# Moving weight sums to accumulating DMAs, splitting the norm squares, and reordering DVE in a decoder layer

## The chip, the cores and the metric

The kernel runs on one core of a Trainium2 chip. The metric is the device time of one execution in microseconds (us). Three runs of the kernel before took 1430.89, 1434.49 and 1436.74 us; the median is 1434.49 us.

## The reference

One decoder layer for a prompt of 1024 tokens and 64 sample tokens (8 sequences of 8), all in float32:

```python
h = rmsnorm(x, g_mix) * (1.0 + scale1) + shift1
proj = h @ w_in                                  # pooling input, query, key/value latent, rotary key
...                                              # pooling mixer, and latent attention over a paged cache
x = x + gate1 * (concat([pool_out, attn_out]) @ w_out)       # out-projection, 1024 x 1024
h2 = rmsnorm(x, g_mlp) * (1.0 + scale2) + shift2
x = x + gate2 * (square(relu(h2 @ w_up)) @ w_down)           # 1024 -> 4096 -> 1024
y = rmsnorm(x, g_final)
```

The change lies in the last four lines: the out-projection, the norm behind it, the MLP and the last norm.

## The kernel before, in words

Everything from the out-projection on is a chain of nine stages of the same form. Stage 0 is the out-projection; stages 1, 3, 5 and 7 are each a quarter of the up-projection, stages 2, 4, 6 and 8 the matching quarter of the down-projection. In a stage a 1024 x 1024 weight block multiplies the activations of 1088 tokens.

The block product is done with seven products instead of eight (Strassen's scheme in Winograd's form): the weight block is cut into quarters A11, A12, A21, A22 (512 x 512), the activations into four (`b11` to `b22`, 512 rows x 544 tokens). A product is called M1 to M7. `ADDED` says which sum of quarters is its weight: M2 takes A12, M1 A11, M4 A22, M7 A11+A21, M5 A21+A22, M6 A21+A22+A11, M3 all four. Signs are taken care of in the activations and in how the result is added. M1, M2 and M3 take an activation quarter as it stands; M5 and M7 a difference of two in `t_tmp`; M6 takes `b12 - b22 - b11` and M4 continues from it, both in `t2_sum` (four pieces, one per k). The order of the products (`ORDERS`) is M2, M1, M6, M7, M4, M5, M3 in stages 1 to 7 (`EARLY`) and M5, M3, M1, M6, M7, M4, M2 in stages 0 and 8 (`LATE`).

One product is a phase of four steps, one per 128 rows of the contraction, k = 0 to 3. So a stage has 28 steps, and all have 252, numbered j. `place(j)` gives the stage w, the position of the phase in it, k, and the product m. In a step TensorE multiplies a 128 x 512 piece of the weight with a 128 x 544 piece of the activations, into 8 units of 128 x 272 (2 halves p, 4 units i), one per PSUM bank. Each unit takes three matmuls (`products`), since each operand is split into a high part and a rest, both float32r: w_hi x_hi, w_hi x_lo, w_lo x_hi. That makes 24 matmuls per step, all recorded on line 1350.

The engines work ahead of TensorE in rings of four buffers:

- ScalarE makes x_hi and w_hi (`high(j)`, lines 1805 and 1782), when TensorE has finished step j - 4.
- DVE makes the activation difference for step j + 1 (`x_sum`) and then x_lo of step j (`x_low`, line 2418). In odd stages it also makes w_lo (line 2421).
- POOL makes w_lo in the even stages (`w_low`, line 786).
- At the end of a phase its 8 units are taken out of PSUM before TensorE may open the same bank in the next phase (`unit_kept`). In even stages DVE does that (`residual`, line 2437: gate, and add to `xT`); in odd stages ScalarE does it for the products that write first and DVE for M1, M5 and M3 (`added`, line 2447). DVE does this in `kept(phase)`, which stands in its order in front of x_low of the last step of the next phase (j % 4 == 3).

DVE's whole order is the loop over j at lines 2511 to 2537, ScalarE's the one at 1879 to 1912, POOL's the one at 823 to 851, and SP's the loads at 632 to 666. An engine goes through its own list strictly in order, and a wait holds up what comes behind it.

Weight pieces. Six buffers of 1 MB (`quarters`, buffers 0 to 5) hold 512 x 512 quarters. `W_BUFFERS` says which product uses which buffer, `PARTS` which quarters are summed there. From stage 1 on SP loads the first quarter of a sum (`load_weights`) and POOL adds the others to it by accumulating DMAs (`add_weights`, line 779), each of which waits for the landing of the one before. In stage 0 four quarters are loaded to buffers 0 to 3 instead, and POOL adds them with 16 tensor additions (`w_sum`, lines 761 to 770): M5's sum in buffer 5, M3's in buffer 4, M7's in buffer 2. These stand in POOL's order between the w_lo, one step ahead.

The norms. Behind stage 0 the sum of squares of x over 1024 rows is needed. ScalarE squares a quarter of `xT` (4 row tiles x 544 tokens) at a time (`squares`, line 1839; after steps 19, 23, 30 and 31, and 243 and 247 in stage 8). `add_squares` on DVE adds the 8 row tiles of a half down to one in three additions (lines 2483 to 2485), at j = 25, 33 and 249. TensorE sums over the partitions (`total`, line 1376, ahead of steps 24 and 32; `tile_totals`, line 1423, ahead of step 248); the first of these also waits until all units of the phase before are out of their banks. ScalarE takes the root (`root`, lines 1846 and 1847, after steps 27 and 35), DVE the reciprocal (`inverse`) and scales (`scale_h`, line 2495), ScalarE adds the shift (`shift`, line 1854), and only then can stage 1 split the piece. At j = 35 DVE does x_low, `inverse(1)`, the samples' scaling, four `scale_h` and the difference for step 36; M6 of stage 1 is steps 36 to 39.

Of the kernel before, what the change touches and what calls it, by code (L numbers as in the profile page):

```python
# [90 lines left out]
W_SUMMED = [('M5', 'M3', 'M7')] + [()] * (STAGES - 1)  # L91
# [3 lines left out]
W_BUFFERS = [{'M5': 5, 'M3': 4, 'M6': 5, 'M1': 2, 'M7': 2, 'M4': 1, 'M2': 3}]  # L95
W_BUFFERS += [{'M2': 0, 'M1': 2, 'M6': 5 - w % 2, 'M7': 2, 'M4': 1, 'M5': 3, 'M3': 5 - w % 2} for w in range(1, STAGES - 1)]
W_BUFFERS += [{'M5': 0, 'M3': 5, 'M1': 2, 'M6': 0, 'M7': 2, 'M4': 1, 'M2': 3}]
# [3 lines left out]
PARTS[0] = [('A21',), ('A22',), ('A11',), ('A12',), (), ()]  # L101
# [27 lines left out]
W_SUMS = [sum(place(i)[3] in W_SUMMED[place(i)[0]] for i in range(j + 1)) for j in range(STAGES * STEPS)]  # L129
# [3 lines left out]
POOL_LOWS = [sum(place(i)[0] % 2 == 0 for i in range(j + 1)) for j in range(STAGES * STEPS)]  # L133
# [63 lines left out]
def build(nc, x_p, x_s, cache_lat, cache_kr, state, table, c_p, c_s, w_mod, b_mod, g_mix, w_in, g_q, w_uq,  # L197
# [282 lines left out]
    def wait_low(eng, j):  # L480

        if place(j)[0] % 2:
            eng.wait_ge(sem("w_low_dve"), DVE_LOWS[j])
        else:
            eng.wait_ge(sem("w_low"), POOL_LOWS[j])

    def wait_weights(eng, w, m):

        b = W_BUFFERS[w][m]
        if w == 0 or len(ADDED[m]) == 1:  # L490
# [12 lines left out]
    def _(sp):  # L503
# [135 lines left out]
        load_weights(0, 2)  # L639
        sp.wait_ge(sem("pv5"), NPAIR * NB)  # L640
# [845 lines left out]
    def _(act):  # L1486
# [392 lines left out]
        for j in range(4, STAGES * STEPS):  # L1879
# [21 lines left out]
            if j == 27:  # L1901
                root(0)
# [751 lines left out]
```

## Time and profile before

| what | value |
|---|---|
| median of three runs | 1434.49 us |
| the profiled execution | 1428.54 us |
| its span, first to last instruction | 1426.7 us |
| mean granted TensorE clock | 0.969 |
| TensorE matmul busy | 1322.5 us, 93% |
| DVE busy | 995.4 us, 70% |
| ScalarE busy | 676.2 us, 47% |
| POOL busy | 404.6 us, 28% |

The nine stages take the span from about 569 us to its end. Matmuls are pipelined, so one of 290 ns starts every 125 ns and a busy TensorE need not be at its peak. Times in the views count from the span's start. In the timeline and the list of waits, the number in brackets or behind the arrow is how long the engine stood idle before the instruction, with what ended that. Idle time of an engine that TensorE does not wait for costs nothing.

### The profile page before, as it was taken

What the parts mean: (1) busy time and instruction counts of PE and PEld (TensorE: products, weight loads), DVE (VectorE), ACT (ScalarE), POOL (GpSimd) and SP (SyncE); (2) the same over time, 40 slices, a digit from 0 to 9 for tenths busy, and PEclk for the clock granted to TensorE, in tenths of its full rate; (3) what the DMA queues carried; (4) which work ended last, traced back from release to release, by engine and by line L of the source; (5) the groups of instructions that cost most, each with busy time, mean ns of one, the idle gap of its engine ahead of it and who ended that gap; (6) DMA issues with size and microseconds to landing.
All of it is one profiled execution on the core that took longest, in us unless ns stands there. A gap on an engine that the chain in (4) does not pass through costs nothing. (4 is left out here: it accounts for less than half of the span.)

```text
span 1426.7 us, 29277 instructions
## 1 busy us (share of the span) xinstructions
PE 1322.5 (93%) x11700; PEld 1199.6 (84%) x11700; DVE 995.4 (70%) x1747; ACT 676.2 (47%) x1371; POOL 404.6 (28%) x331
## 2 busy tenths in 40 slices
PE   5999989999989999887869999999999999999977
PEld 4899876666666776787869999999999999999977
DVE  4846756655657765498975796758877497867884
ACT  5521555555413224333657434664346733566354
POOL 0032043222312213663010551115411264113440
PEclk9999999999969999998989999999999999999998
DMA  9712233334656763434263562927538274592104
GB/s 349 270 52 62 89 110 124 115 100 146 200 222 220 255 224 139 182 99 109 50 147 107 103 143 81 180 87 137 131 89 178 90 141 117 109 208 48 31 1 126
DMA packets 91777, 191.53 MB, mean 134 GB/s; under 512 B 14295, under 2 KB 21411, under 8 KB 87411
## 3 DMA queue, kind: packets, MB, share of 16 engines
q0 software_dynamic: 27408, 80.75, 24.9%
q1 hardware_dynamic: 63009, 108.84, 22.7%
q8 instruction: 94, 1.54, 0.4%
q10 hardware_dynamic: 1226, 0.08, 0.1%
q14 instruction: 40, 0.33, 0.1%
HBM read 173.62 MB, written 13.79 MB: 131 GB/s over the span
## 5 line engine op out<-in xcount | busy, mean ns | idle before, releaser
L1350 PE MATMUL psa<-x_hi,w_hi 128*128 128x272 f32 x2016 | 589.4, 292 | 39.8 <-DVE xT L2437 18.8
L1350 PE MATMUL psa<-x_hi,w_lo 128*128 128x272 f32 x2016 | 585.6, 290 | 0.0
L1350 PE MATMUL psa<-x_lo,w_hi 128*128 128x272 f32 x2016 | 584.7, 290 | 0.0
L1350 PEld LDWEIGHTS psa<-x_hi,w_hi 128*128 128x128 f32 x2016 | 385.6, 191 | 44.3 <-issue 25.6
L1350 PEld LDWEIGHTS psa<-x_hi,w_lo 128*128 128x128 f32 x2016 | 384.8, 191 | 0.0
L1350 PEld LDWEIGHTS psa<-x_lo,w_hi 128*128 128x128 f32 x2016 | 384.4, 191 | 0.2
L786 POOL TENSOR_TENSOR w_lo<-quarter,w_hi 128x512 fp32r<-128x512 f32 x140 | 206.9, 1479 | 315.8 <-ACT w_hi L1782 315.8
L1782 ACT ACTIVATE w_hi<-quarter 128x512 fp32r<-128x512 f32 x252 | 156.4, 621 | 5.5 <-POOL quarter L768 5.5
L2437 DVE SCALAR_TENSOR_TENSOR xT<-psa,modT,xT 128x272 f32<-128x272 f32 (+1 forms) x280 | 116.9, 470 | 0.0
L1805 ACT ACTIVATE x_hi<-t_sum 128x544 fp32r<-128x544 f32 x72 | 47.6, 661 | 116.1 <-PE psa L1350 68.6
L1805 ACT ACTIVATE x_hi<-t_tmp 128x544 fp32r<-128x544 f32 x71 | 47.1, 663 | 107.8 <-PE psa L1350 97.9
L2418 DVE TENSOR_TENSOR x_lo<-t_tmp,x_hi 128x544 fp32r<-128x544 f32 x71 | 60.9, 858 | 41.2 <-ACT x_hi L1805 40.6
L793 POOL TENSOR_SCALAR prob<-prob,rden 128x128 f32<-128x128 f32 (+3 forms) x64 | 47.6, 745 | 129.7 <-DVE rden L2232 129.3
L2418 DVE TENSOR_TENSOR x_lo<-t_sum,x_hi 128x544 fp32r<-128x544 f32 x72 | 67.9, 943 | 21.5 <-ACT x_hi L1805 21.5
L2418 DVE TENSOR_TENSOR x_lo<-g_all,x_hi 128x544 fp32r<-128x544 f32 x48 | 37.9, 791 | 63.0 <-ACT x_hi L1805 63.0
L1690 ACT ACTIVATE prob<-psa,nmx 128x128 f32<-128x128 f32 (+3 forms) x64 | 47.3, 739 | 69.9 <-DVE nmx L2249 69.3
L2421 DVE TENSOR_TENSOR w_lo<-quarter,w_hi 128x512 fp32r<-128x512 f32 x112 | 76.5, 683 | 0.0
L779 POOL DMA_DIRECT2D quarter<-in_w_up x20 | 25.9, 1392 | 168.6 <-DVE w_lo L2421 168.6
L2249 DVE TENSOR_REDUCE nmx<-psa 128x1 f32<-128x128 f32 (+3 forms) x64 | 48.1, 753 | 31.9 <-PE psa L1110 31.6
L2418 DVE TENSOR_TENSOR x_lo<-h_all,x_hi 128x544 fp32r<-128x544 f32 x48 | 34.7, 723 | 45.9 <-ACT x_hi L1805 45.9
L1805 ACT ACTIVATE x_hi<-h_all 128x544 fp32r<-128x544 f32 x48 | 31.8, 662 | 59.4 <-PE psa L1350 58.8
L1314 PE MATMUL psa<-page,pT 128*64 128x256 f32 x512 | 59.0, 383 | 0.0
(327 smaller groups left out, 2286.1 us busy)
## 6 DMA issues: line engine op xcount, KB each, us to landing
quarter<-in_w_down POOLq DMA_DIRECT2D x21, 1024.0 KB, 8.7
quarter<-in_w_up SPq DMA_DIRECT2D x20, 1024.0 KB, 5.3
quarter<-in_w_up POOLq DMA_DIRECT2D x20, 1024.0 KB, 9.3
quarter<-in_w_down SPq DMA_DIRECT2D x20, 1024.0 KB, 5.1
wmod<-in_w_mod SPq DMA_DIRECT2D x8, 2048.0 KB, 8.2
wm<-in_w_mod SPq DMA_DIRECT2D x4, 2048.0 KB, 19.5
x_scr<-xT SPq DMA_DIRECT2D x1, 4352.0 KB, 19.9
xT<-x_scr SPq DMA_DIRECT2D x4, 1088.0 KB, 7.6
```

What stands on the lines that cost most here:

```text
L779: g.dma_start(quarters[b][:, :, :], w_part(w, PARTS[w][b][n]), accum_op=ALU.add).then_inc(sem(f"added_in{b}"), 16)
L786: g.tensor_tensor(w_lo[j % 4][:, :], w_piece(j), w_hi[j % 4][:, :].bitcast(F32), ALU.subtract).then_inc(sem("w_low"), 1)
L793: g.tensor_scalar(prob[:, i % 3, :n], prob[:, i % 3, :n], rden[:, i % 4:i % 4 + 1], 1.0, ALU.mult, ALU.mult)\
L1314: mm = pe.matmul(bank(2)[64 * h:64 * h + 64, 0:C], pT[:, j % 2, t, h, :], page_buf[PAGE_SLOTS[NPAIR * b + j]][:, 4 * h + t, :], start=(j = ...
L1350: mm = pe.matmul(tail_bank(p, i)[:, 0:HB], a[:, i * P:i * P + P], x[:, HB * p:HB * p + HB], start=(m in OPENS and k == 0 and q == 0), stop ...
L1690: act.activation(prob[:, i % 3, 0:n], psa[:, 2048 + 1024 * (i % 2):2048 + 1024 * (i % 2) + n], ACT.Exp, bias=nmx[:, i % 4:i % 4 + 1], accu ...
L1782: act.activation(w_hi[j % 4][:, :], w_piece(j), ACT.Copy).then_inc(sem("w_high"), 1)
L1805: act.activation(x_hi[j % 4][:, :], x_piece(j), ACT.Copy).then_inc(sem("x_high"), 1)
L2249: v.reduce_max(nmx[:, i % 4:i % 4 + 1], psa[:, 2048 + 1024 * (i % 2):2048 + 1024 * (i % 2) + n], axis=AX_X, negate=True)\
L2418: tt(x_lo[j % 4][:, :], x_piece(j), x_hi[j % 4][:, :].bitcast(F32), ALU.subtract).then_inc(sem("x_low"), 1)
L2421: tt(w_lo[j % 4][:, :], w_piece(j), w_hi[j % 4][:, :].bitcast(F32), ALU.subtract).then_inc(sem("w_low_dve"), 1)
L2437: v.scalar_tensor_tensor(out=xT[:, c, c0:c0 + N], in0=out[:, 0:N], scalar=modT[:, gate, 0:1], in1=xT[:, c, c0:c0 + N], op0=ALU.mult, op1=A ...
```

## The change

- Stage 0's weight sums are made as in the other stages. Buffers are those of stage 8 (M5 and M6 in buffer 0, M3 in 5, M1 and M7 in 2). SP loads five quarters, the fifth (A21 to buffer 5) when pair 26 of the attention is done; POOL issues six accumulating DMAs: A22 to buffer 0, A22 and A11 to buffer 5 before its first w_lo, A12 to buffer 5 after the w_lo of step 1, A11 to buffer 0 after M5, A21 to buffer 2 after M1. The 16 additions and their semaphore are gone.
- w_lo of stage 1 is made by POOL; DVE makes it only in stages 3, 5 and 7 (`LOW_ON_DVE`).
- POOL's later accumulations are issued at the ends of phases: two of them three steps later (after the fourth and sixth phase), the second quarter of M5 after M6 instead of during it. SP's loads for stage 1 follow the new buffers; those for later stages keep their places.
- `add_squares` works on a quarter: two additions (2 x 544 and 544 columns), and a third for the second quarter of a half. They stand at j = 20, 24, 28, 32, 244 and 248, after x_low. On ScalarE the third square moves from after step 30 to after step 27, ahead of `root(0)`.
- In stages 2 to 8 the subtraction `b12 - b22` of M6 is made in M1's steps (`t_begun`, after x_low), and `x_sum` of M6 does only the second one.
- `kept(8)` (M1 of stage 1) moves from j = 39 to j = 37, ahead of that step's `scale_h`, `x_sum` and `x_low`. At j = 35 two `scale_h` come before the samples' scaling; the other six follow in pairs at j = 36, 37 and 38 instead of two more at once and pairs at 36 and 37.
- Some semaphores are shared under other names.

```diff
-W_SUMMED = [('M5', 'M3', 'M7')] + [()] * (STAGES - 1)
+W_BUFFERS = [{'M2': 0, 'M1': 2, 'M6': 5 - w % 2, 'M7': 2, 'M4': 1, 'M5': 3, 'M3': 5 - w % 2} for w in range(STAGES)]
+W_BUFFERS[0] = W_BUFFERS[-1] = {'M5': 0, 'M3': 5, 'M1': 2, 'M6': 0, 'M7': 2, 'M4': 1, 'M2': 3}
-PARTS[0] = [('A21',), ('A22',), ('A11',), ('A12',), (), ()]
+LOW_ON_DVE = (3, 5, 7)
+SQUARED = ((0, 0), (1, 0), (1, 1), (0, 1), (0, 1), (1, 1))
...
+        sp.wait_ge(sem("pv5"), 26)
+        load_weights(0, 5)
         sp.wait_ge(sem("pv5"), NPAIR * NB)
         load_weights(0, 3)
...
-        w_sum(0)
+        add_weights(0, 0, 1)
+        add_weights(0, 5, 1)
+        add_weights(0, 5, 2)
         for j in range(STAGES * STEPS):
-            if j + 1 < STAGES * STEPS:
-                w_sum(j + 1)
-            if place(j)[0] % 2 == 0:
+            w, pos, k, m = place(j)
+            if w not in LOW_ON_DVE:
                 w_low(j)
+            if j == 1:
+                add_weights(0, 5, 3)
+            if k < 3:
+                continue
+            if m == 'M1':
+                wait_low(g, j)
+                add_weights(w, 2, 1)
+            if ORDERS[w] is LATE and m == 'M5':
+                wait_low(g, j)
+                add_weights(w, 0, 2)
+            if ORDERS[w] is EARLY and m == 'M6':
+                wait_low(g, j)
+                add_weights(w, 5 - w % 2, 3)
+                add_weights(w, 3, 1)
...
+            if pos == 3 and w < STAGES - 1:
+                add_weights(w + 1, 4 + w % 2, 1)
+            if pos == 5 and w < STAGES - 1:
+                add_weights(w + 1, 4 + w % 2, 2)
...
             if j == 27:
+                squares(1, 1, 8 * 6, 1)
                 root(0)
-            if j == 30:
-                squares(1, 1, 8 * 6, 1)
...
             elif m == 'M6':
-                chain(tt(t2, b12, b22, ALU.subtract))
+                if w < 2:
+                    chain(tt(t2, b12, b22, ALU.subtract))
+                else:
+                    v.wait_ge(sem("t_begun"), BEFORE["t_begun"] + 4 * (w - 2) + k + 1)
                 s = tt(t2, t2, b11, ALU.subtract)
...
+        def t_begun(j):
+            w, pos, k, m = place(j)
+            if w < 2 or m != 'M1':
+                return
+            if w % 2 == 0:
+                v.wait_ge(sem("g_done"), BEFORE["g_done"] + 16 * (w // 2 - 1) + G_DONE[0, 1] + k + 1)
+            v.wait_ge(sem("x_low"), j)
+            tt(t2_sum[:, k, :], x_quarter(w, 0, 1, k), x_quarter(w, 1, 1, k), ALU.subtract).then_inc(sem("t_begun"), 1)
...
         def add_squares(n):
+            row_half, half = SQUARED[n]
+            s = h_all[:, 4 * row_half:4 * row_half + 4, HT * half:HT * half + HT]
+            v.wait_ge(sem("n_sq"), n + 1)
             chain(tt(s[:, 0:2, :], s[:, 0:2, :], s[:, 2:4, :], ALU.add))
+            if n % 2 == 0:
+                tt(s[:, 0, :], s[:, 0, :], s[:, 1, :], ALU.add)
+            else:
+                chain(tt(s[:, 0, :], s[:, 0, :], s[:, 1, :], ALU.add))
+                rows = h_all[:, :, HT * half:HT * half + HT]
+                tt(rows[:, 0, :], rows[:, 0, :], rows[:, 4, :], ALU.add).then_inc(sem("n_sum"), 1)
...
-            if j % 4 == 3:
+            if j % 4 == 3 and j != 39:
                 kept(phase)
-            if j in (25, 33, 249):
-                add_squares({25: 0, 33: 1, 249: 2}[j])
+            if j == 37:
+                kept(8)
             if j == 35:
                 x_low(35)
                 inverse(1)
+                scale_h(1, 4)
+                scale_h(1, 0)
                 sample_scale(v, chain, h_all[:, :, TP:T], xT[:, :, TP:T], rr[:, TP - HT:HT], A2, M_SH2).then_inc(sem("h_samples"), 1)
-                for c in (4, 0, 5, 1):
-                    scale_h(1, c)
                 x_sum(36)
                 continue
-            if j in (36, 37):
-                scale_h(1, j - 30)
-                scale_h(1, j - 34)
+            if j in (36, 37, 38):
+                scale_h(1, j - 31)
+                scale_h(1, j - 35)
             if j + 1 < STAGES * STEPS:
                 x_sum(j + 1)
             x_low(j)
+            t_begun(j)
+            if j in (20, 24, 28, 32, 244, 248):
+                add_squares((20, 24, 28, 32, 244, 248).index(j))
```

## Rows read from the trace of the kernel before

**Rows 1.** The page's busy times: us, share of the span, instructions, by engine.

```profile
PE 1322.5 (93%) x11700; PEld 1199.6 (84%) x11700; DVE 995.4 (70%) x1747; ACT 676.2 (47%) x1371; POOL 404.6 (28%) x331
```

**Rows 2.** List of TensorE's waits: us in total, times, longest us.

```profile
PE psa L1350 <- DVE xT L2437: 18.8, 9, 3.6
PE psa L1350 <- DVE g_all L2447: 14.0, 2, 13.2
PE psa L1423 <- DVE xT L2437: 7.7, 1, 7.7
PE psa L1376 <- DVE xT L2437: 7.1, 1, 7.1
```

**Rows 3.** Timeline of TensorE at its stops: start us, us, instruction, [idle before <-releaser].

```profile
580.27 0.39 PE L1350 MATMUL psa<-x_hi,w_hi 128*128 128x272 f32 x1 [4.11 <-POOL w_lo L786]
...
592.23 0.37 PE L1350 MATMUL psa<-x_hi,w_hi 128*128 128x272 f32 x1 [2.67 <-DVE xT L2437]
...
620.05 0.36 PE L1350 MATMUL psa<-x_hi,w_hi 128*128 128x272 f32 x1 [3.56 <-DVE xT L2437]
...
666.98 2.15 PE L1376 MATMUL psa<-h_all,ones 128*128 128x272 f32 x4 [7.12 <-DVE xT L2437]
...
725.02 0.57 PE L1350 MATMUL psa<-x_hi,w_hi 128*128 128x272 f32 x1 [13.17 <-DVE g_all L2447]
...
814.47 0.36 PE L1350 MATMUL psa<-x_hi,w_hi 128*128 128x272 f32 x1 [2.45 <-DVE xT L2437]
```

**Rows 4.** Timeline of DVE in M1 and M6 of stage 2.

```profile
792.10 0.73 DVE L2418 TENSOR_TENSOR x_lo<-g_all,x_hi 128x544 fp32r<-128x544 f32 x1 [2.27 <-ACT x_hi L1805]
...
800.81 0.90 DVE L2437 SCALAR_TENSOR_TENSOR xT<-psa,modT,xT 128x272 f32<-128x272 f32 x2
...
805.86 1.82 DVE L2418 TENSOR_TENSOR x_lo<-t_sum,x_hi 128x544 fp32r<-128x544 f32 x1
```

**Rows 5.** The page's group for w_lo on DVE: busy us, mean ns | idle before.

```profile
L2421 DVE TENSOR_TENSOR w_lo<-quarter,w_hi 128x512 fp32r<-128x512 f32 x112 | 76.5, 683 | 0.0
```

**Rows 6.** Busy time by stretch behind stage 4's stop: PE, PEld, DVE, ACT, POOL, PEclk, DMA.

```profile
986.00:990.00 4.00, 4.00 (x22) 4.00 (x22) 3.96 (x9) 0.00 (x0) 1.35 (x2) 0.59 0.77 133
```

**Rows 7.** Timeline of POOL: the first weight sums of stage 0, and chained accumulations.

```profile
549.07 2.50 POOL L761 TENSOR_TENSOR quarter<-quarter,quarter 128x512 f32<-128x512 f32 x2 [12.35 <-PE psa L1314]
...
1264.61 1.27 POOL L779 DMA_DIRECT2D quarter<-in_w_down  x1 [15.08 <-DMA quarter<-in_w_down]
1274.48 1.27 POOL L779 DMA_DIRECT2D quarter<-in_w_down  x1 [8.60 <-DMA quarter<-in_w_down]
```

**Rows 8.** DMA issues: count, KB each, median us from issue to landing.

```profile
quarter<-in_w_down POOLq DMA_DIRECT2D x21, 1024.0 KB, 8.7
...
quarter<-in_w_out SPq DMA_DIRECT2D x4, 1024.0 KB, 6.1
```

**Rows 9.** Timeline of DVE around the norm's additions of stage 0.

```profile
641.85 2.66 DVE L2418 TENSOR_TENSOR x_lo<-t_sum,x_hi 128x544 fp32r<-128x544 f32 x1
...
653.42 3.52 DVE L2483 TENSOR_TENSOR h_all<-h_all 128x2176 f32<-128x2176 f32 x1
...
692.50 2.42 DVE L2483 TENSOR_TENSOR h_all<-h_all 128x2176 f32<-128x2176 f32 x1
694.95 1.29 DVE L2484 TENSOR_TENSOR h_all<-h_all 128x1088 f32<-128x1088 f32 x1
```

**Rows 10.** Timeline of ScalarE around the root.

```profile
661.09 1.28 ACT L1846 ACT_TABLE_LOAD   x1
...
680.94 2.01 ACT L1839 ACTIVATE h_all<-xT 128x2176 f32<-128x2176 f32 x1
```

**Rows 11.** Timeline of DVE in M6 of stage 1.

```profile
717.85 0.72 DVE L2405 TENSOR_TENSOR t_sum<-h_all 128x544 f32<-128x544 f32 x1
...
721.81 0.72 DVE L2405 TENSOR_TENSOR t_sum<-h_all 128x544 f32<-128x544 f32 x1 [1.24 <-ACT h_all L1854]
...
724.45 1.82 DVE L2447 TENSOR_TENSOR g_all<-psa,g_all 128x272 f32<-128x272 f32 x5
```

More of the change, by code:

```diff
@@ L126, in place @@
     return w, r // 4, r % 4, ORDERS[w][r // 4]
-W_SUMS = [sum(place(i)[3] in W_SUMMED[place(i)[0]] for i in range(j + 1)) for j in range(STAGES * STEPS)]
+LOW_ON_DVE = (3, 5, 7)
+SQUARED = ((0, 0), (1, 0), (1, 1), (0, 1), (0, 1), (1, 1))
 X_SUMS = [sum(place(i)[3] in X_SUMMED for i in range(j + 1)) for j in range(STAGES * STEPS)]
-POOL_LOWS = [sum(place(i)[0] % 2 == 0 for i in range(j + 1)) for j in range(STAGES * STEPS)]
+POOL_LOWS = [sum(place(i)[0] not in LOW_ON_DVE for i in range(j + 1)) for j in range(STAGES * STEPS)]
 DVE_LOWS = [j + 1 - n for j, n in enumerate(POOL_LOWS)]
@@ L480, in wait_low @@
     def wait_low(eng, j):
-        if place(j)[0] % 2:
+        if place(j)[0] in LOW_ON_DVE:
             eng.wait_ge(sem("w_low_dve"), DVE_LOWS[j])
@@ L749, in gather_rope @@
                                  bass.IndirectOffsetOnAxis(idx[:, b, 4:5], 0)).then_inc(sem(f"pkr_in{b % 2}"), 16)
-        def w_sum(j):
-            w, pos, k, m = place(j)
-            if m not in W_SUMMED[w]:
-                return
-            a21, a22, a11, a12, s4, s2 = (q[:, k, :] for q in quarters)
-            if m == 'M5':
-                g.wait_ge(sem("quarter_in0"), BEFORE["quarter_in0"] + 16)
-                g.wait_ge(sem("quarter_in1"), BEFORE["quarter_in1"] + 16)
-                g.wait_ge(sem("pv5"), 26)
-                s = g.tensor_tensor(s2, a21, a22, ALU.add)
-            elif m == 'M3':
-                g.wait_ge(sem("quarter_in2"), BEFORE["quarter_in2"] + 16)
-                g.wait_ge(sem("quarter_in3"), BEFORE["quarter_in3"] + 16)
-                g.wait_ge(sem("at_mm"), 1)
-                g.wait_ge(sem("x_low"), 2)
-                chain(g.tensor_tensor(s2, s2, a11, ALU.add))
-                s = g.tensor_tensor(s4, a12, s2, ALU.add)
-            else:
-                s = g.tensor_tensor(a11, a11, a21, ALU.add)
-            s.then_inc(sem("w_sum"), 1)
         def add_weights(w, b, n):
@@ L781, in w_low @@
         def w_low(j):
-            if place(j)[3] in W_SUMMED[place(j)[0]]:
-                g.wait_ge(sem("w_sum"), BEFORE["w_sum"] + W_SUMS[j])
             g.wait_ge(sem("w_high"), j + 1)
@@ L1777, in w_high @@
                 act.wait_ge(sem("pv5"), RING_PAIRS[0][j])
-            if m in W_SUMMED[w] or w == 0 and m == 'M6':
-                act.wait_ge(sem("w_sum"), BEFORE["w_sum"] + W_SUMS[j])
-            else:
-                wait_weights(act, w, m)
+            wait_weights(act, w, m)
             act.activation(w_hi[j % 4][:, :], w_piece(j), ACT.Copy).then_inc(sem("w_high"), 1)
@@ L2418, in x_low @@
             tt(x_lo[j % 4][:, :], x_piece(j), x_hi[j % 4][:, :].bitcast(F32), ALU.subtract).then_inc(sem("x_low"), 1)
-            if place(j)[0] % 2:
+            if place(j)[0] in LOW_ON_DVE:
                 v.wait_ge(sem("w_high"), j + 1)
```

78 lines of the change are left out of this document (25 added, 53 removed), and 1 row of the table SHARED.

## Prediction, put on record before the result

> **What bounds the kernel now.** I read the page's busy shares first: TensorE is busy for 93% of the span, DVE for 70%, POOL for 28% [rows 1]. So only TensorE's stops, and what its clock loses after them, can be won. The list of waits of TensorE is read next: the matmul line L1350 stands 18.8 us for DVE's residual line L2437 and 14.0 us for the additions of L2447, and the two norm sums (L1376, L1423) stand 7.1 and 7.7 us for L2437 [rows 2]. The timeline of TensorE then dates them [rows 3]: 4.11 us before 580.27 (for POOL's w_lo), 2.67 before 592.23, 3.56 before 620.05, 7.12 before the first norm sum at 666.98, 13.17 before 725.02, and 2.45 before 814.47. That last one is the first of four alike: it comes at each M6 of stages 2, 4, 6 and 8. Between 592.23 and 620.05 lie eight steps, so a step takes (27.82 - 3.56) / 8 = 3.0 us, a phase of four 12.1. The diff touches every one of these places. The question at each is whether the work goes away from in front of TensorE or stands there in another order.
>
> **A price used everywhere.** A 128x544 subtraction on DVE takes 0.73 us alone; one that meets a w_lo of POOL takes 1.82 [rows 4]. I take +1.1 us for each DVE operation on SBUF that meets a w_lo; w_lo itself takes 0.68 us on DVE [rows 5]. Residuals, which read PSUM, run at 0.45 us each beside POOL (two in 0.90) [rows 4].
>
> **1. M6's first subtraction moved to M1 (stages 2 to 8).** In the even stages DVE does two subtractions and one x_lo per step of M6, behind 8 residuals. Per phase that is 12 x 0.73 + 8 x 0.45 + 4 x 1.1 = 16.8 us against 12.1, and what ran ahead covers all but the 2.45 us stop. After, M6 has one subtraction, 13.8 us by the same count, as M7 has today with no stop behind it in the list of waits. M1 gets the other one, but there DVE stands 2.27 us waiting for x_hi ahead of a single x_lo [rows 4], which hides it; without that cover the stop would only move one phase forward. The wait on t_begun is for DVE's own work of a phase before; queued behind it are x_lo and the residuals, but it is never late. Four stops go: 4 x 2.45 = 9.8 us. Behind the stops in stages 4 and 8 the granted clock also falls to its lower level of 1.2 GHz for a while (the mean is 0.59 over 986 to 990) [rows 6]: 0.41 of full speed lost over 4 us is 1.6 us there, and I take 2.5 for the two. **Gain 12.3** (bounds 8 to 13). The odd stages show no stop there and gain 0.
>
> **2. Weight sums of stage 0 by DMA.** 16 POOL operations go (M5 4, M3 8, M7 4). Six 1 MB accumulations and one more load come. The new load into buffer 5 leaves when pair 26 is done, which 549.07 shows, and takes 6.1 us alone [rows 7, 8]; beside the accumulation into buffer 0 I take 8, so 557. POOL then waits for it, accumulates A22, waits for that landing, accumulates A11, does w_lo of steps 0 and 1, waits again, accumulates A12, and only then does w_lo of steps 2 and 3. Queued behind each wait are these w_lo, and TensorE waits for them. A chain of two such accumulations goes from 1264.61 to 1274.48, 9.87 us per link [rows 7]; in traffic POOL stood 15.08 us for one. So the issues are at 557, 566.9 and 576.8, w_lo of step 2 ends at 576.8 + 1.3 + 1.3 = 579.4, and its matmuls (1.5 us) and the value products (estimated 1.4) let step 3 start at 582.3 against 580.27: **2.0 lost**. M3's weights are complete at 586.7, 2.5 us of splitting on: 589.2, ahead of step 4 (592.23 + 2), so not on the path. Bounds: links of 8.7 give 0.6 gained, of 17 give 20 lost. I take the chained row as the nearest. The Trainium skill's page "DMA: Bandwidth & Descriptors", section "Anatomy of one DMA — SWDGE (gpsimd) path", fits 2.0 us plus the bytes over 436 GB/s to such a transfer, 4.4 us for 1 MB as an estimate; by it w_lo of step 2 would not wait, step 3 would come about 4 us sooner than now, and the sum below would be 16 instead of 10, 1418.5, inside the forecast's own range. The chained row, at twice the page's figure, decides.
> Without the sums DVE also runs freer before 620.05: its stop should shrink to that of the other even stages, 3.56 to 2.45. **1.0 gained** (0 to 3). M7's weights are added 3 steps and more before they are split.
>
> **3. Norm squares by quarters.** Before, three additions stand after x_lo of step 24: alone they take 2.42 + 1.29 + 0.73 = 4.4 us (as from 692.50 on); at 653.42, beside POOL, the first takes 3.52 [rows 9]. After, 1.29 + 0.73 = 2.0 us stand at step 20 and 2.7 us at step 24. The first lot is not hidden: from step 20 to 23 DVE works without idle time, and one x_lo takes 2.66 us beside a DMA issue and a w_lo [rows 9]. That issue moves three steps on, so I take 1.4 us. The second saves 1.7 us and one meeting with w_lo, 2.5 in all. Net **1.0 gained** at 666.98 (0 to 4).
> But the square of the third quarter moves ahead of the root on ScalarE: 2.01 us, and the table load of 1.28 us, done early at 661.09 while ScalarE waited, now comes behind it [rows 10]. The root ends 2.0 us later. Behind it DVE's chain (reciprocal, scaling, x_lo) just reaches the first step of stage 1. There the third quarter's additions come in step 28, ahead of scaling: 2.0. Three w_lo that left DVE give 3 x 0.68 back, but POOL's w_lo can now meet three operations, 3 x 1.1. Sum 2.0 + 2.0 - 2.0 + 3.3 = 5.3 late. At step 32 the last quarter (2.7) and two meetings (2.2) stand ahead of the scaling that ScalarE's shift needs before it empties M2's units: 4.4 late, where ScalarE now runs without a wait. Without meetings they are 2.0 and 2.2. **8 lost** (4 to 10), near the upper end, as w_lo comes in every step.
> The Trainium skill's page "SBUF — State Buffer", section "Who interferes with whom", speaks against exactly this move: a DVE instruction with two SBUF inputs and a GpSimd instruction that reads SBUF exclude one another for the whole instruction. What it would make of the whole of stage 1 is rival (c).
>
> **4. The burst at 725.02.** M1's additions move ahead of steps 37 to 39 in DVE's order. DVE's chain takes 717.85 to 721.81 = 4.0 us per step of M6 (with 1.24 us for ScalarE's shift) and the additions start at 724.45 [rows 11]. After, they come with x_lo of step 36, some 10.5 us sooner. But step 37 then waits for 2.9 us of additions (five take 1.82) plus a link of the chain less the w_lo (3.3), and step 38 for a link with a meeting (4.4), where TensorE's pace is 3.0. It stops for 3.2 and 1.4 again, of which the half clock before 736 hides about 1. 10.5 - 4.6 + 1 is **7 gained** (4 to 13).
>
> **5. Stage 8's squares.** The same trade: 2.0 us and up to one meeting added before step 244, where TensorE already waits, against 1.7 and up to one meeting less before the 7.7 us stop. **1.3 lost** (-2 to +2). Later accumulations in stages 1 to 7 still land a phase before their use: 0. SP's loads are only renumbered.
>
> **Sum.** 12.3 - 2.0 + 1.0 + 1.0 - 8 + 7 - 1.3 = 10.0 us. The profiled execution took 1428.54 us (span 1426.7), so 1418.5; the runs' median of 1434.49 lies 6 us above it, so **1424.5** there.
>
> **The rivals.**
> (a) The bursts come free: the w_lo in stage 1 meet DVE less than counted and ScalarE's order does not bind, so the 8 lost become 2 and the burst gives 12. Gain 12.3 - 2 + 2 - 2 + 12 + 1 = 23, so 1411. For it: POOL is idle for 72% of the span [rows 1]. Against: w_lo comes once per step, exactly when DVE works.
> (b) Slower: the links of the chain on POOL take 15 us and more (the 15.08 us stand), since A12's load for M2, four loads of x and M6's own accumulation share the engines from 569 on. With the stand and its issue, 17 us a link, and 20 for the third, M3's weights are there at 557 + 54 = 611 and step 4 starts at 613.5 rather than 592.23: 21 lost, 12 gained elsewhere, 1444. Against: nothing else that TensorE needs is loaded then, and loads alone land in 6.1. It decides from a link of about 15 us on, where the gain is 0.
> (c) No change: POOL's and DVE's exclusion rules all of stage 1, 28 x (1.1 - 0.68) = 11.8 us on the path where I count 5.3 and two meetings, and the burst's gain goes with it. 12.3 - 2 + 2 - 12 - 1 is about 0: 1434. For it: the 1.82 us row. Against: M7 of the even stages carries the same load without a stop.
>
> **Chances.** Forecast 0.50 (its own range 1417 to 1432), (a) 0.20, (b) 0.12, (c) 0.18. The range 1408 to 1438 leaves out about 2 in 10. About 0.5%, 7.2 us, is what a measurement can tell, so faster means below 1427.3. The forecast gives 0.37 faster and 0.13 same, (a) 0.20 faster, (c) 0.15 same and 0.03 faster, (b) 0.02 same and 0.10 slower: 0.60, 0.30, 0.10.
>
> **What would show it.** Right: no stop of TensorE at the M6 of stages 2 to 8; three stops of 1 to 4 us in place of the 13.17; step 3 of stage 0 and the phases M2 and M1 of stage 1 later than now, each against the stop ahead of it; POOL standing on its own landings before w_lo of step 0 and 2. Wrong: a link far from 9.9 us, a table load ahead of the square, x_lo at 0.72 throughout stage 1, or a new stop at M1 in the even stages.

## The result, and the profile after

The changed kernel takes 1428.67 us (median of 20 runs, 1423.93 to 1437.65) against 1433.63 us before (20 runs beside it, of which one took 4469.86 us; the median hardly feels it). The ratio is 0.997, 95% interval 0.9956 to 0.9984: some 4 us gained, where 10 were forecast. By the prediction's own bound of 0.5% that is no change. The profiled execution took 1427.27 us, its span 1425.5.

TensorE stays the bound, as in [rows 1]:

```profile
PE 1326.9 (93%) x11700; PEld 1202.8 (84%) x11700; DVE 993.5 (70%) x1725; ACT 676.5 (47%) x1371; POOL 429.7 (30%) x349
```

The list of TensorE's waits after the change (us in total, times, longest us) stands beside [rows 2]:

```profile
PE psa L1321 <- DVE xT L2417: 21.4, 9, 7.0
...
PE psa L1321 <- issue: 5.4, 2, 3.9
PE psa L1394 <- DVE xT L2417: 5.0, 1, 5.0
PE psa L1347 <- DVE xT L2417: 4.5, 1, 4.5
PE psa L1347 <- ACT g_all L1830: 4.1, 1, 4.1
PE psa L1321 <- POOL w_lo L758: 3.6, 1, 3.6
PE psa L1321 <- DVE g_all L2427: 3.1, 2, 2.2
```

The waits for residuals (18.8 us before, now 21.4, again nine) did not shrink. What shrank are the first norm sum of stage 0 (7.1 to 4.5), that of stage 8 (7.7 to 5.0) and the burst of additions (14.0 to 3.1). The second norm sum of stage 0, where TensorE waited 1.5 us for ScalarE, now waits 4.1. The timeline of TensorE after dates them, as [rows 3] did before:

```profile
574.19 0.57 PE L1321 MATMUL psa<-x_hi,w_hi 128*128 128x272 f32 x1 [3.89 <-issue]
...
582.79 0.39 PE L1321 MATMUL psa<-x_hi,w_hi 128*128 128x272 f32 x1 [3.56 <-POOL w_lo L758]
...
601.84 0.56 PE L1321 MATMUL psa<-x_hi,w_hi 128*128 128x272 f32 x1 [7.02 <-DVE xT L2417]
...
692.85 0.57 PE L1321 MATMUL psa<-x_hi,w_hi 128*128 128x272 f32 x1 [5.83 <-DVE xT L2417]
...
727.72 0.56 PE L1321 MATMUL psa<-x_hi,w_hi 128*128 128x272 f32 x1 [2.24 <-DVE g_all L2427]
...
734.29 0.53 PE L1321 MATMUL psa<-x_hi,w_hi 128*128 128x272 f32 x1 [1.90 <-DVE x_lo L2398]
...
747.59 0.36 PE L1321 MATMUL psa<-x_hi,w_hi 128*128 128x272 f32 x1 [2.53 <-ACT g_all L1830]
...
810.24 0.36 PE L1321 MATMUL psa<-x_hi,w_hi 128*128 128x272 f32 x1 [0.93 <-DVE xT L2417]
```

Three things are to be seen. The tail starts with stops before its first and third step, and the one before step 4 grew from 2.67 to 7.02. The 13.17 us at step 36 became 2.24, with 1.90 and 2.53 behind it. And the stop of M6 at 814.47 is gone, but one of 0.93 stands a phase ahead of it, at M1 (810.24); stages 4 and 6 show the same, stage 8 one of 0.80. The starts of the steps, read from both timelines, say where the time went. Pair 26, the last common point, is done at 549.07 before and 549.29 after.

| start of step | 4 | 12 | 24 | 28 | 32 | 36 | 40 | 56 (stage 2) | 140 (stage 5) | 224 (stage 8) | 248 |
|---|---|---|---|---|---|---|---|---|---|---|---|
| before, us | 592.23 | 620.05 | 668.54 | 683.19 | 698.09 | 725.02 | 739.70 | 787.80 | 1047.28 | 1303.53 | 1391.45 |
| after, us | 601.84 | 629.88 | 673.30 | 692.85 | 712.49 | 727.72 | 747.59 | 797.16 | 1052.11 | 1307.02 | 1390.33 |
| difference | +9.6 | +9.8 | +4.8 | +9.7 | +14.4 | +2.7 | +7.9 | +9.4 | +4.8 | +3.5 | -1.1 |

So 9.6 us are lost before step 4, where 2.0 were forecast. Stage 1 as a whole, from step 28 to 56, is level, and the gain of stages 2 to 8 just pays for the start. Why step 4 is late stands in the timeline of POOL, SP's queue and ScalarE after:

```profile
549.29 0.37 SPq L618 DMA_DIRECT2D quarter<-in_w_out  x1
...
561.23 1.29 POOL L753 DMA_DIRECT2D quarter<-in_w_out  x1 [14.41 <-DMA quarter<-in_w_out]
571.54 1.27 POOL L753 DMA_DIRECT2D quarter<-in_w_out  x1 [9.02 <-DMA quarter<-in_w_out]
572.31 3.01 POOL L758 TENSOR_TENSOR w_lo<-quarter,w_hi 128x512 fp32r<-128x512 f32 x2
580.15 1.29 POOL L753 DMA_DIRECT2D quarter<-in_w_out  x1 [4.82 <-DMA quarter<-in_w_out]
580.97 3.00 POOL L758 TENSOR_TENSOR w_lo<-quarter,w_hi 128x512 fp32r<-128x512 f32 x2
...
595.37 0.63 ACT L1750 ACTIVATE w_hi<-quarter 128x512 fp32r<-128x512 f32 x1 [4.33 <-DMA quarter<-in_w_out]
```

The load into buffer 5 leaves at 549.29; the chain that waits for it issues at 561.2, 571.5 and 580.2 (forecast: 557, 566.9, 576.8). M3's weights can only be split from 595.4 on (586.7). The first links are right (10.3 and 8.6 against 9.87). The load ahead of them (11.6 us against 8) and the last link (15.1 against 9.9) are not, as the DMA issues of the two show (KB, us from issue to landing):

```profile
quarter<-in_w_out SPq DMA_DIRECT2D x1, 1024.0 KB, 11.6
...
quarter<-in_w_out POOLq DMA_DIRECT2D x1, 1024.0 KB, 15.1
```

The list of waits names DVE's residuals as what ended the stop of 7.02, but they only pass the wait on. ScalarE takes x_hi of step 5 behind the w_hi that waits for the landing, and DVE takes the residuals behind x_lo of steps 5 and 6:

```profile
596.58 3.07 DVE L2398 TENSOR_TENSOR x_lo<-cat,x_hi 128x544 fp32r<-128x544 f32 x2 [4.79 <-ACT x_hi L1773]
599.57 3.35 DVE L2417 SCALAR_TENSOR_TENSOR xT<-psa,modT,xT 128x272 f32<-128x272 f32 x8
```

From the landing (595.29) to step 4 this takes 6.5 us.

### The profile page after: what moved, and what is told of

Read it like the earlier page. It is cut to its first block and busy times, and to the rows that moved or that the text cites. A ratio compares the mean times of both kernels' runs of the same rounds, so it can differ in the third digit from the quotient of the medians.

```text
span 1425.5 us, 29271 instructions
## 1 busy us (share of the span) xinstructions
PE 1326.9 (93%) x11700; PEld 1202.8 (84%) x11700; DVE 993.5 (70%) x1725; ACT 676.5 (47%) x1371; POOL 429.7 (30%) x349
## 5 line engine op out<-in xcount | busy, mean ns | idle before, releaser
L1321 PE MATMUL psa<-x_hi,w_hi 128*128 128x272 f32 x2016 | 590.1, 293 | 37.9 <-DVE xT L2417 21.4
L758 POOL TENSOR_TENSOR w_lo<-quarter,w_hi 128x512 fp32r<-128x512 f32 x168 | 250.3, 1498 | 324.0 <-ACT w_hi L1750 323.9
L2398 DVE TENSOR_TENSOR x_lo<-t_tmp,x_hi 128x544 fp32r<-128x544 f32 x71 | 65.4, 921 | 33.9 <-ACT x_hi L1773 33.5
L2398 DVE TENSOR_TENSOR x_lo<-t_sum,x_hi 128x544 fp32r<-128x544 f32 x72 | 55.0, 764 | 27.6 <-ACT x_hi L1773 27.3
L2401 DVE TENSOR_TENSOR w_lo<-quarter,w_hi 128x512 fp32r<-128x512 f32 x84 | 57.4, 683 | 0.0
```

Source lines behind the costliest of these rows:

```text
L758: g.tensor_tensor(w_lo[j % 4][:, :], w_piece(j), w_hi[j % 4][:, :].bitcast(F32), ALU.subtract).then_inc(sem("w_low"), 1)
L1321: mm = pe.matmul(tail_bank(p, i)[:, 0:HB], a[:, i * P:i * P + P], x[:, HB * p:HB * p + HB], start=(m in OPENS and k == 0 and q == 0), stop ...
L2398: tt(x_lo[j % 4][:, :], x_piece(j), x_hi[j % 4][:, :].bitcast(F32), ALU.subtract).then_inc(sem("x_low"), 1)
L2401: tt(w_lo[j % 4][:, :], w_piece(j), w_hi[j % 4][:, :].bitcast(F32), ALU.subtract).then_inc(sem("w_low_dve"), 1)
```

## The experiments

Executions reach pair 26 at different times before any changed instruction runs (549.1 us before, up to 558.9 in one run below), so starts of steps are compared from a point they share, and whole kernels by their ratio to before in the same chip's runs.

**The parts one by one.** First the kernel before with one part each, then all parts but the sums.

M6's subtraction alone:

```diff
-                chain(tt(t2, b12, b22, ALU.subtract))
+                if w < 2:
+                    chain(tt(t2, b12, b22, ALU.subtract))
+                else:
+                    v.wait_ge(sem("t_begun"), BEFORE["t_begun"] + 4 * (w - 2) + k + 1)
...
             x_low(j)
+            t_begun(j)
```

> The kernel before with one part of the change alone: M6's first subtraction stands in M1's phase (stages 2 to 8). By the prediction's step 1 it gains 12.3 us, no stop is left at M6, and M1 shows none. By the theory formed from the two traces the cover in M1 is partial: a stop of about 1.1 us at the M1 of stages 2, 4 and 6 takes the place of one of 2.4, and the gain is about 5.9 us in stages 2 to 7 and some 2 in stage 8, 7 to 8 in all. By the rival that a stop is only moved one phase on, the gain is under 2.

Measured: ratio 0.9931 (0.9905 to 0.9957), 9.9 us gained. The timeline shows what M1 did with the subtraction (DVE, L2424; last line TensorE):

```profile
795.89 0.72 DVE L2431 TENSOR_TENSOR x_lo<-g_all,x_hi 128x544 fp32r<-128x544 f32 x1 [2.27 <-ACT x_hi L1805]
796.53 1.82 DVE L2424 TENSOR_TENSOR t_sum<-g_all 128x544 f32<-128x544 f32 x1
...
802.30 1.81 DVE L2424 TENSOR_TENSOR t_sum<-g_all 128x544 f32<-128x544 f32 x1
804.04 0.49 DVE L2450 SCALAR_TENSOR_TENSOR xT<-psa,modT,xT 128x272 f32<-128x272 f32 x1
...
804.67 0.36 PE L1350 MATMUL psa<-x_hi,w_hi 128*128 128x272 f32 x1 [0.89 <-DVE xT L2450]
```

The three subtractions ahead of the residuals take 1.81 to 1.82 us each, as each meets a w_lo. The first two hide in DVE's waits for x_hi; the third stands right ahead of the residuals, and TensorE waits 0.89 us (1.05 by the starts of the matmuls around it). The fourth comes behind the residuals and takes 0.71. The cover is partial, as expected from the traces. The gain lies between that theory's 7 to 8 and the forecast 12.3.

M1's burst alone:

```diff
-            if j % 4 == 3:
+            if j % 4 == 3 and j != 39:
                 kept(phase)
+            if j == 37:
+                kept(8)
```

and the scalings of step 35 to 38 reordered as in the change.

> The kernel before with M1's burst of additions and the order of the scalings around it moved, and nothing else. By the prediction's step 4 it gains 7 us (4 to 13): the 13.17 us stop goes and two of 3.2 and 1.4 return. The traces gave 6.5 between steps 32 and 40 of the changed kernel, so both theories expect 6 to 7 here if the parts are independent. If the gain there came from POOL splitting the weights of stage 1, this kernel, where DVE splits them, gains under 4.

Measured: ratio 1.0006 (0.9986 to 1.0026). Nothing gained. Its timeline of TensorE, and the busy times by stretch behind it (PE, PEld, DVE, ACT, POOL, PEclk, DMA):

```profile
720.42 0.36 PE L1350 MATMUL psa<-x_hi,w_hi 128*128 128x272 f32 x1 [4.16 <-DVE g_all L2447]
...
727.51 0.39 PE L1350 MATMUL psa<-x_hi,w_hi 128*128 128x272 f32 x1 [2.31 <-DVE w_lo L2421]
...
740.53 0.36 PE L1350 MATMUL psa<-x_hi,w_hi 128*128 128x272 f32 x1 [2.01 <-ACT g_all L1862]
```

```profile
720.40:741.00 20.60, 16.25 (x100) 15.69 (x101) 17.05 (x30) 13.71 (x26) 2.57 (x2) 0.83 0.44 104
741.00:791.00 50.00, 50.00 (x390) 50.00 (x389) 30.18 (x54) 31.73 (x67) 5.21 (x4) 0.97 0.51 132
```

The stop shrinks from 13.17 to 4.16, 9.0 us. But step 36 to step 56 takes 69.81 us against 62.78: 4.3 us in two new stops, and 2.7 beside them, some 2 of which are clock. The granted clock falls to its lower level (1.2 GHz) behind each of the three stops, where before it did so behind the one: from step 36 to 56 its mean is 0.93, against 0.95, and over the 50 us from 741 on 0.97, where before has 1.00. That leaves 2.0 us in the trace, and no difference in the runs.

The quarters alone (with w_lo of stage 1 on POOL):

```diff
             if j == 27:
+                squares(1, 1, 8 * 6, 1)
                 root(0)
-            if j == 30:
-                squares(1, 1, 8 * 6, 1)
...
-            if j in (25, 33, 249):
-                add_squares({25: 0, 33: 1, 249: 2}[j])
+            if j in (20, 24, 28, 32, 244, 248):
+                add_squares((20, 24, 28, 32, 244, 248).index(j))
```

> The kernel before with the norm squares summed by quarters, the square of the third quarter ahead of the root, and the w_lo of stage 1 on POOL; nothing else. By the prediction's steps 3 and 5 it loses 8.3 us: 1.0 gained at the first norm sum, 8 lost in steps 24 to 32 of the tail, 1.3 lost in stage 8. By the traces the loss of steps 24 to 32 is 9.6 and the stretch ahead of it gains 5.1, so about 4.5 is lost, 5 to 6 with stage 8. If the 5.1 came from the weight sums that left POOL, this kernel does not show them and loses 9 to 10.

Measured: ratio 1.001 (0.9991 to 1.0029), 1.4 us lost, not 8.3. By the starts of its steps: 2.65 gained from 20 to 24, 4.9 and 4.7 lost up to 28 and 32, 2.4 and 0.7 given back up to 36 and 40, where TensorE waits for DVE anyway, and 2.0 gained from 240 to 248 in stage 8.

All but the sums: the three parts above in one kernel; stage 0 keeps its additions on POOL.

> The change without its weight sums by DMA: stage 0 sums its weights on POOL as before, all other parts are in. By the prediction's prices (2.0 lost and 1.0 gained by the sums) it is 1 us faster than the changed kernel. By the theory from the traces the sums cost 9.6 us up to the fifth step of the tail, and without them the kernel is 8 to 10 us faster than the changed one, 12 to 14 faster than before. If POOL's additions get in DVE's way between steps 12 and 24, some 4 of this is given back.

Measured: ratio 0.9921 (0.9892 to 0.9951), 11.3 us gained. The sums by DMA cost the difference to 0.997, 7 us (2 to 12 by the two intervals; 8.8 in the two traces, from pair 26 to the last step).

**What makes the chain of M3's weights late.** Four edits of the changed kernel. The first takes the w_lo out from behind the landings:

```diff
         add_weights(0, 5, 1)
-        add_weights(0, 5, 2)
...
-            if j == 1:
+            if j == 3:
+                add_weights(0, 5, 2)
                 add_weights(0, 5, 3)
```

> The changed kernel with one move on POOL: w_lo of steps 0 to 3 ahead of the second and third accumulation of M3's weights, so that no w_lo of M5 waits for a landing. By the theory that the chain of landings sets the start (A22 at 571.3, A11 at 579.9, A12 at 595.3), step 3 of the tail starts 6 us sooner and step 4 not sooner, the stop before step 4 grows by the same 6, and the time stays within 2 us of the changed kernel (ratio to before 0.996 to 0.998). By the rival that the w_lo queued behind the landings were the loss, the kernel gains 6 us (ratio 0.993).

Measured: ratio 0.9994 (0.9973 to 1.0016). From its POOL issues and TensorE's stop:

```profile
569.87 1.29 POOL L753 DMA_DIRECT2D quarter<-in_w_out  x1 [14.40 <-DMA quarter<-in_w_out]
...
590.61 2.58 POOL L753 DMA_DIRECT2D quarter<-in_w_out  x2 [8.46 <-DMA quarter<-in_w_out]
...
611.18 0.57 PE L1321 MATMUL psa<-x_hi,w_hi 128*128 128x272 f32 x1 [17.40 <-DVE xT L2417]
```

Step 3 (at 586.04) now starts 16.2 us behind the chain's first issue, not 25.5; step 4 starts 41.3 us behind it, in the changed kernel 40.6. The stop before step 4 grew to 17.40 us. A12 lands at 604.65, and step 4 follows 6.5 us later, as in the changed kernel. So the landings set step 4, and POOL's order only says where TensorE waits.

The second takes some of the traffic away from beside A12:

```diff
-        sp.wait_ge(sem("at_mm"), 1)
+        sp.wait_ge(sem("x_low"), 6)
         x_back(2, 0, 1)
         x_back(3, 1, 1)
...
-            if ORDERS[w] is LATE and m == 'M5':
+            if ORDERS[w] is LATE and m == ('M5' if w else 'M3'):
```

> The changed kernel with other transfers taken away from beside A12's accumulation: two of the four loads of x, the load for stage 1 and M6's own accumulation leave after step 5 of the tail is split, not between 584 and 588. By the theory of contention, A12's link falls from 15.1 us to about 10, step 4 starts 4 to 5 us sooner and the kernel gains as much (ratio to before 0.993 to 0.995), if the loads that come later are still in time. By the rival that this accumulation takes 15 us on its own, nothing changes (0.997).

Measured: ratio 0.9975 (0.9955 to 0.9995), and the link took 15.1 us again, with step 4 again 6.5 us behind the landing. A miss: what I moved was not what lengthens it. Left beside it were the first two loads of x, which leave in the same microsecond. The third edit holds those too:

```diff
+        sp.wait_ge(sem("at_mm"), 1)
+        sp.wait_ge(sem("added_in5"), BEFORE["added_in5"] + 48)
         x_back(0, 1, 0)
         x_back(1, 0, 0)
...
```

> The changed kernel with all four loads of x held until A12's accumulation has landed, and M6's accumulation and the load for stage 1 behind that, so that A12's link has the engines to itself. By the theory that two loads of x that leave with it are what makes it 15.1 us, the link is 8.5 to 10 us, as the links before it and [rows 7], step 4 of the tail starts 5 to 6 us sooner against the first accumulation's issue (56.5 us after it in the changed kernel), and the kernel is about 5 us faster than the changed one (ratio to before 0.993 to 0.995), less if the first load of x then comes late. By the rival that the third link is long by itself, it stays at 15 us, the loads of x come 10 us later and the kernel loses some 5.

A12's issue in this kernel:

```profile
quarter<-in_w_out POOLq DMA_DIRECT2D x1, 1024.0 KB, 8.5
```

The link fell from 15.1 to 8.5 us. Step 4 starts 36.4 us behind the chain's first issue, 4.2 sooner, and 9.8 behind A12's landing: that landing no longer sets it. The stop before it is 2.64, as in before, and DVE runs without idle time from x_lo into the residuals at 601.01, so the first load of x, which lands at 600.1, does not hold them. What is left is that steps 0 to 3 are late: TensorE still stops 3.2 us before step 2 for the w_lo behind the second link. The two loads of x beside the accumulation are what made its other 6.6 us. In the runs (ratio 0.9962, 0.9943 to 0.9981) the kernel can't be told from the changed one: the gain of 5 us that was expected did not follow. Counted from the issue of the load into buffer 5, step 4 comes 3.0 us sooner, as that load took 12.9 us here.

The fourth shortens what runs ahead of the chain, M5's own accumulation:

```diff
-        add_weights(0, 0, 1)
+        g.wait_ge(sem("quarter_in0"), BEFORE["quarter_in0"] + 16)
+        g.dma_start(quarters[0][:, 0:1, :], w_part(0, 'A22')[:, 0:1, :], accum_op=ALU.add).then_inc(sem("added_in0"), 16)
```

> The changed kernel, with M5's accumulation cut to one of its four slices (M5's weights then lack most of A22; nothing else is left out). By the theory of contention, the load into buffer 5, which leaves 3.9 us after that accumulation, lands some 4 us sooner than the 11.6 us it takes in the changed kernel, and the first link, the second and step 4 come as much sooner against the issue of that load (step 4 at 48 to 49 us after it in place of 52.6). By the rival that this load is held up by the loads beside it and not by the accumulation, it stays above 10.5 us and step 4 moves by under 1.5.

This kernel leaves out three of the four slices of M5's accumulation, and ran once, so only its trace is read. The load into buffer 5:

```profile
quarter<-in_w_out SPq DMA_DIRECT2D x1, 1024.0 KB, 7.8
```

It lands 3.8 us sooner, close to the 8 us of the forecast, and step 4 starts 46.3 us after its issue (52.6; in before step 4 starts 43.2 us after pair 26). That is 6.3 us sooner: 3.8 by the load, most of the rest by A12's link, 12.8 us here. M5's accumulation is what held the load up.

**What the quarters cost in stage 1.** The quarters alone, with w_lo of stage 1 left on DVE (`LOW_ON_DVE = (1, 3, 5, 7)`):

> The kernel before with the norm squares by quarters, as in the run with the quarters alone, but with w_lo of stage 1 left on DVE. By the prediction's price (3.3 us for three meetings with POOL against 2.0 us for three w_lo on DVE, twice) the 4.9 and 4.7 us lost at steps 28 and 32 shrink by 1 to 1.5 each, and the kernel is 1 to 3 us faster than with w_lo on POOL. By rival (c), that DVE's and POOL's meetings rule stage 1, the loss goes almost wholly and the stretch gains 5 us or more. If the additions and the square's place alone are the cause, the loss of 9.6 stays.

Measured: ratio 0.9989 (0.9974 to 1.0004), 3 us faster than with w_lo on POOL. The intervals of the two overlap; the traces show 3.4 from step 24 to 56, and the losses at steps 28 and 32 fall from 4.9 and 4.7 to 3.3 and 2.5. The third quarter's additions on DVE, first beside POOL's w_lo, then without it:

```profile
677.77 2.38 DVE L2484 TENSOR_TENSOR h_all<-h_all 128x1088 f32<-128x1088 f32 x1
680.19 1.69 DVE L2486 TENSOR_TENSOR h_all<-h_all 128x544 f32<-128x544 f32 x1
```

```profile
680.38 1.29 DVE L2484 TENSOR_TENSOR h_all<-h_all 128x1088 f32<-128x1088 f32 x1
681.70 0.72 DVE L2486 TENSOR_TENSOR h_all<-h_all 128x544 f32<-128x544 f32 x1
```

Each meeting costs 1.0 to 1.1 us, the price the prediction used. Then the same kernel with the third quarter's additions moved on:

```diff
-            if j in (20, 24, 28, 32, 244, 248):
...
+            if j == 32:
+                add_squares(2)
+                add_squares(3)
```

> The kernel before with quarters, w_lo of stage 1 on DVE, and the third quarter's additions moved from step 28 to step 32, beside the fourth's. The third quarter's square stays ahead of the root on ScalarE. By the prediction's terms the 3.3 us lost at step 28 with w_lo on DVE are 2.0 for the square and the rest for the additions, so 2.0 stay lost at step 28, and step 32 loses about 2 more than the 2.5 it lost. If the square's place costs nothing, nothing is lost at step 28; if it is all of it, 3.3 stay. In all within 1.5 us of the run with the additions at step 28 (ratio to before about 0.999).

Measured: 1.3 us lost at step 28 and 5.2 at step 32, ratio 0.9996 (0.9976 to 1.0017). So of 4.9 us at step 28, 1.6 are the exchange of w_lo, 2.0 the additions and 1.3 the square ahead of the root. Moved additions only cost at the other place.

**A version that beats both.** M6's move, with quarters only at the first norm sum and in stage 8 (additions at 20, 24, 244 and 248; the rest of stage 1 as before):

> The kernel before with M6's subtraction moved, and quarters only where the trace showed them to gain: at the first norm sum (additions at steps 20 and 24) and at stage 8's (244 and 248); the second norm sum, the square's place, w_lo and M1's additions as before. M6's move measured 9.9 us; the quarters' trace showed 2.5 gained at step 24 and 2.7 at step 248, so 14 to 15 us faster than before (ratio 0.990). If the first quarters only shift the wait to the root, 11 to 12 (0.992). By the prediction's prices it is 12.3 + 1.0 - 1.3 = 12 faster.

Measured: 1417.99 us, ratio 0.9903 (0.9876 to 0.9931). The starts show 2.6 us gained from 20 to 24 and 2.6 from 244 to 248. With the burst's move on top:

> The kernel with M6's move and the two norm sums by quarters, and M1's burst of additions moved as in the change. By the prediction's step 4 it is 7 us faster than without the burst (ratio to before 0.985 to 0.986). By the traces the stop at step 36 shrinks by 9.0 us, but 2.5 and 2.2 us of stops return at steps 37 and 40 and the clock takes most of the rest: 0 to 2 us faster (0.989 to 0.9905).

Measured: 0.9896 (0.987 to 0.9922): the burst is again worth nothing that shows; its stops are those of the burst alone, to 0.1 us.

Then one of four subtractions was left in M6, to free M1:

```diff
-            if w < 2 or m != 'M1':
+            if w < 2 or m != 'M1' or k == 3:
```

> The kernel with M6's move and the two norm sums by quarters, but only three of M6's four first subtractions stand in M1; the last one of each phase stays in M6. Theory: the 1.05 us stop at M1 comes from the last one, which meets a w_lo (1.81 us) right ahead of the residuals; in M6 there is now room for one. Then M1's stop falls below 0.3 us, none returns at M6, and 4 x 1.05 = 4 us more are gained (ratio to before 0.987 to 0.988). Rival: work on DVE is only moved between two full phases; M6's stop returns with 0.5 us or more and the time stays (0.990).

Measured: 0.99 (0.9874 to 0.9926), M1's stop still there. Both theories missed: the timeline has the fourth behind the residuals, where it cost nothing, and the third ahead of them. So the third was left out (`k == 2`):

> As the kernel with three of four subtractions in M1, but the third of each phase stays in M6: it is the third, not the fourth, that stands right ahead of the residuals (it took 1.81 us beside a w_lo, and the fourth comes behind the residuals). By the theory that this one instruction makes M1's stop of 1.06 us, the stop falls below 0.3 us in stages 2, 4 and 6, none of more than 0.5 returns at M6, and about 4 us are gained on the kernel with all four moved (ratio to before 0.987 to 0.988). By the rival that DVE's two phases are both full, a stop of 0.5 us or more returns at M6 and the time stays (0.990).

Measured: **1413.38 us, ratio 0.9858 (0.9832 to 0.9883)**, the fastest kernel of this study. DVE in M1 and M6 of stage 2:

```profile
800.83 0.71 DVE L2431 TENSOR_TENSOR x_lo<-g_all,x_hi 128x544 fp32r<-128x544 f32 x1
801.47 3.35 DVE L2450 SCALAR_TENSOR_TENSOR xT<-psa,modT,xT 128x272 f32<-128x272 f32 x8
...
809.62 0.71 DVE L2406 TENSOR_TENSOR t_sum<-g_all 128x544 f32<-128x544 f32 x1
```

The residuals follow x_lo at once, and the third subtraction, now in M6 (L2406), takes 0.71 us without a w_lo beside it. No stop is left in M1 or M6 of stages 2 to 8.

## Why the prediction was wrong

Its forecast was a gain of 10 us; 4 to 5 were measured. What failed is step 2, the weight sums by DMA. By step, each part's ratio times 1432 us:

| step | forecast | measured |
|---|---|---|
| 1, M6's subtraction | 12.3 gained | 9.9 gained (6 to 14) |
| 2, sums by DMA | 1.0 lost (2.0 lost, 1.0 gained) | 7 lost (2 to 12) |
| 3 and 5, quarters | 8.3 lost | 1.4 lost (-1.3 to +4.2) |
| 4, burst | 7 gained | nothing (3.7 lost to 2.0 gained) |

The rows need not add up exactly: steps 1, 3, 4 and 5 together measured 11.3 gained. That their forecasts sum to 11.0 is luck: the quarters cost 6.9 us less than forecast, the burst's 7 did not come, and M6 gave 2.4 less.

*Step 2* is the one that failed for the result. Its mechanism held: POOL stood on its own landings, w_lo behind them, and the first two links, with little beside them, are 10.3 and 8.6 us, about as [rows 7] said. Three terms were mis-sized. The load into buffer 5 took 11.6 us, not 8, because M5's accumulation ran beside it; and the last link took 15.1, not 9.9, because two loads of x left with it. And from M3's weights to step 4 it was 6.5, not 2.5, as the x_lo of steps 5 and 6 and the residuals stand behind the splitting. With that, "M3's weights ... not on the path" fell: they came at 595.3, the stop before step 4 is theirs, and step 4 is 9.6 us late, not 2.0. This is rival (b)'s reason, loads of x sharing the engines, on one link instead of three, so 9 us instead of 21. The rival was dismissed with "nothing else that TensorE needs is loaded then, and loads alone land in 6.1"; the loads themselves need not be urgent to delay one that is. The 1.0 counted for the stop at step 12 came (3.56 to 2.56), but the longer stop before step 4 also costs clock: steps 4 to 8 take 13.3 us at a mean granted clock of 0.90, 12.1 at 1.00 before. Another 2.5 us, not counted, came back between steps 12 and 24 (5.1 gained there, 2.6 of it by the quarters). The estimate of 4.4 us a link, from the Trainium skill's "DMA: Bandwidth & Descriptors", section "Anatomy of one DMA — SWDGE (gpsimd) path", is exceeded even by a link alone (8.5 us): the measurement decides.

*Step 1* put the gain in the right places, inside its bounds; "M1 ... hides it" failed in part. It looked at one wait of 2.27 us and priced the subtraction once, not three of 1.82 of which the last stands at the residuals. "Without that cover the stop would only move one phase forward" is what happened to 0.9 of the 2.45 us; leaving the third subtraction behind won it back.

*Step 3* placed both losses and sized them to half a microsecond (5.3 and 4.4 forecast, 4.9 and 4.7 measured), by the right price, though it booked 8 for the two. In the changed kernel the meetings are as many as counted, three behind step 28 and two behind step 32, but on the additions and one scaling (1.0 to 1.1 us each): the x_lo stay at 0.71 to 0.73 from step 28 to 35. The prediction took x_lo at 0.72 throughout stage 1 as a sign against it, and the price held all the same. What step 3 missed is the other side: the first norm sum gained 2.65, not 1.0, and 3.1 us were absorbed up to steps 36 and 40, where TensorE stops for DVE anyway; the prediction kept stops there in its step 4 and did not set the lateness against them.

*Step 4*: the returned stops were right in sum (4.6 forecast, 4.3 measured), the second at step 40 for ScalarE, not at 38. The shrinking was 9.0, not 10.5. And the term "of which the half clock before 736 hides about 1" had the wrong sign: the lower clock followed each of the three short stops as it had followed the long one, and cost some 2 us more than before.

*Step 5*: the sign was wrong, 2.0 gained instead of 1.3 lost, at the end of its bounds. Step 244 lost only 0.7, and step 248 gained 2.7.

*Rival (c)* is bounded: with w_lo of stage 1 on DVE the kernel gains about 3 us, so the meetings matter but do not rule the stage. The rule it came from, in the Trainium skill's "SBUF — State Buffer", section "Who interferes with whom" (a DVE instruction with two SBUF inputs and a GpSimd one that reads SBUF exclude one another), is borne out instruction by instruction (2.38 us for 1.29). *Rival (a)* fell with the burst; the quarters' cost in sum is near its number, but not for its reason, as the losses at steps 28 and 32 came in full.

Some sums in the prediction are off by a little, which changes nothing above: at step 32, 2.7 and 2.2 make 4.9 and not 4.4; at the first norm sum 1.7 and a meeting of 1.1 make 2.8 and not 2.5; in step 2, links of 8.7 us would gain 0.3, not 0.6, and links of 17 lose 18, not 20.

What stays open: the parts together gained 11.3, one by one 7.6. Their intervals allow for this, and the starts show no interplay (from step 32 to 40 the burst alone gains 3.6 and the quarters 3.1, both together 6.6), so whether there is one is not settled. Nor does a run shorten the load into buffer 5 and the last link at once: counted from that load's issue, step 4 came 6.3 us sooner with M5's accumulation cut and 3.0 with the loads of x held, and what the two return together is not shown.

## What to carry to other kernels

When additions leave an engine for accumulating DMAs, draw up every transfer of that stretch, urgent or not: the sum of what is in flight sizes each link, not the duration of one alone. When an instruction is moved into another engine's idle time, follow it to the last instruction before the next consumer; only those ahead of it count (leaving one of four behind took the ratio from 0.9903 to 0.9858, some 6 us). And a long stop turned into several short ones is not worth the difference of their lengths, since the clock fell behind each here.

## What the runs showed of the hardware

From 540 to 610 us the engines of the DMA are almost full, by the share of the queues (packets, MB, share of 16 engines):

```profile
q1 hardware_dynamic: 6096, 12.33, 49.2%
q0 software_dynamic: 2705, 5.64, 43.2%
```

In before, q0 has 0.9% there. An accumulated MB, nearly all of q0, held the engines 70 x 0.432 / 5.64 = 5.4 us in this stretch, a loaded one 2.8. By that, as an estimate, the two loads of x (1.11 MB each) add 6.2 us to A12's link; measured are 6.6. The Trainium skill's "DMA: Bandwidth & Descriptors", section "Rules for kernel authors", says that an accumulation reads its destination before it writes it, and that transfers issued from different engines interleave on the same 16; the twofold share, and A12's 15.1 us beside two loads against 8.5 alone, agree.

In M1 of stage 2, a subtraction put behind x_lo met the w_lo of the same step three times of three, since w_lo starts just before x_lo ends (796.46 and 796.61 in the kernel with M6's subtraction alone): 1.81 to 1.82 us each. The third of them took 0.71 in M6.
